# The last two experts of a routed layer run one after the other, with the final norm's left half multiplied early

**Profiler page.** How to read it: one execution, slowest core, us unless ns; L and a number is a source line. 1 busy time by engine, 2 the same in 40 slices (tenths; PEclk the granted TensorE clock), 3 DMA queues, 4 the chain that set the end, 5 groups by cost and what they waited for, 6 DMA issues and landing times.

```text
span 870.8 us, 12296 instructions
## 1 busy us (share of the span) xinstructions
PE 832.9 (96%) x4941; PEld 548.3 (63%) x4941; DVE 412.5 (47%) x616; ACT 278.4 (32%) x451; POOL 45.0 (5%) x79
## 2 busy tenths in 40 slices
PE   7999999999999999999999999999999999888984
PEld 7999999999999988886433444434443444233331
DVE  6866666667787755557164133322233222321217
ACT  5544444446777743442210211011110111001113
POOL 4000000001322400000000000000000000000000
PEclk9999999999999999999999999999999999999997
DMA  9555555557566378669999999999999999999993
GB/s 257 143 150 144 145 145 144 146 153 203 164 178 178 118 289 345 235 252 395 399 382 392 421 421 420 422 422 420 421 421 421 421 421 421 422 422 421 421 413 129
DMA packets 127792, 266.42 MB, mean 306 GB/s; under 512 B 9618, under 2 KB 93683, under 8 KB 103411
## 3 DMA queue, kind: packets, MB, share of 16 engines
q1 hardware_dynamic: 127570, 265.76, 81.5%
q10 hardware_dynamic: 178, 0.05, 0.0%
HBM read 263.69 MB, written 2.10 MB: 305 GB/s over the span
## 4 chain that ended last, share of the span: by engine, by line
PE 72%; issue 11%; DMA 11%; DVE 4%; ACT 1%; POOL 0%; POOLq 0%; SPq 0%; DVEq 0%; ACTq 0%
PE ps L1810 21%; PE ps L1827 10%; PE ps L1514 9%; PE ps L1515 9%; PE ps L1519 9%; PE ps L1837 4%; DMA w_late<-in_exp_w_up 3%; DMA w_slot<-in_exp_w_down 3%; DMA w_slot<-in_exp_w_up 3%; PE ps L1783 2%; DMA raw<-in_w_in 1%; PE ps L1592 1%; PE ps L1570 1%; PE ps L1590 1%; DVE h_res L1317 1%
## 5 line engine op out<-in xcount | busy, mean ns | idle before, releaser
L1810 PE MATMUL ps<-w_slot,x_t 128*64 128x512 f32 x960 | 239.5, 600 | 7.3 <-DMA w_slot<-in_exp_w_up 6.2
L1514 PE MATMUL ps<-xt_hi,w_hi 128*128 128x272 f32 (+1 forms) x640 | 163.8, 291 | 2.5 <-DVE xt_lo L966 2.5
L1515 PE MATMUL ps<-xt_lo,w_hi 128*128 128x272 f32 (+1 forms) x640 | 160.4, 286 | 0.0
L1810 PEld LDWEIGHTS ps<-w_slot,x_t 128*64 128x64 f32 x960 | 75.6, 136 | 127.6 <-issue 126.8
L954 DVE TENSOR_TENSOR w_lo<-raw,w_hi 128x2048 fp32r<-128x2048 f32 x56 | 127.8, 2286 | 40.8 <-ACT w_hi L694 40.6
L1304 DVE SCALAR_TENSOR_TENSOR h_res<-ps,gates,h_res 128x1024 f32<-128x1024 f32 x60 | 76.8, 1283 | 127.8 <-PE ps L1837 127.8
L694 ACT ACTIVATE w_hi<-raw 128x2048 fp32r<-128x2048 f32 x56 | 107.1, 1915 | 91.2 <-DMA raw<-in_w_in 51.2
L1514 PEld LDWEIGHTS ps<-xt_hi,w_hi 128*128 128x128 f32 x640 | 121.0, 189 | 6.0 <-issue 5.6
L1515 PEld LDWEIGHTS ps<-xt_lo,w_hi 128*128 128x128 f32 x640 | 120.9, 189 | 0.3
L1827 PE MATMUL ps<-w_slot,h_f 128*64 128x512 f32 x424 | 96.2, 598 | 8.1 <-DVE h_f L1336 7.8
L1519 PE MATMUL ps<-xt_hi,w_lo 128*128 128x272 f32 (+1 forms) x640 | 87.8, 285 | 0.0
(11 more groups left out here) (269 smaller groups left out, 841.6 us busy)
## 6 DMA issues: line engine op xcount, KB each, us to landing
w_slot<-in_exp_w_gate SPq DMA_DIRECT2D x62, 1024.0 KB, 17.9
w_slot<-in_exp_w_up SPq DMA_DIRECT2D x58, 1024.0 KB, 17.5
w_slot<-in_exp_w_down SPq DMA_DIRECT2D x53, 1024.0 KB, 19.0
raw<-in_w_in SPq DMA_DIRECT2D x40, 1024.0 KB, 5.7
raw<-in_w_out SPq DMA_DIRECT2D x16, 1024.0 KB, 5.0
w_late<-in_exp_w_up SPq DMA_DIRECT2D x6, 1024.0 KB, 17.6
w_late<-in_exp_w_down SPq DMA_DIRECT2D x4, 1024.0 KB, 22.9
w_slot<-in_exp_w_down SPq DMA_DIRECT2D x8, 512.0 KB, 21.4
```

The lines of the kernel that those rows point to most:

```text
L1514: eng.matmul(o, w_hi[s][:, k, :], act_hi[:, k, t0:], start=(k == 0), stop=False, skip_group_check=True)
L1515: eng.matmul(o, w_hi[s][:, k, :], act_lo[:, k, t0:], start=False, stop=False, skip_group_check=True)
L1810: ins = eng.matmul(ps[side * C:(side + 1) * C, bank, :], x(2 * j + c), w_slot[slots[side]][:, half, c * F:(c + 1) * F], start=(j + c == 0) ...
```

**Old kernel.**

- median of 3 runs: 873.22 us (872.91 to 873.39)
- time of the profiled execution: 872.53 us
- its span: 870.8 us
- PE / DVE / ACT busy over the span: 832.9 / 412.5 / 278.4 us
- mean granted TensorE clock: 0.992
- chain that ended last, by engine: PE 72%, issue 11%, DMA 11%, DVE 4%
- 1 MB down load, issue to landing: 19.0 us (median)

**Computes.**

```python
def hier_moe(x, rg_w, rg_b, re_w, re_b, w_gate, w_up, w_down):
    ...                      # gate: (n, 16), top-1 group of 4, then top-2 of its 4 experts
    y = jnp.zeros_like(xt)
    for e in range(N_EXPERTS):                       # 16 experts, D_MODEL 2048, D_EXPERT 512
        he = jax.nn.silu(xt @ w_gate[e]) * (xt @ w_up[e])
        y = y + gate[:, e:e + 1] * (he @ w_down[e])
    return y.reshape(shape)

def reference(...):
    ...                      # mixer: h = h + [RG-LRU || differential attention] @ w_out
        h = h + hier_moe(rmsnorm(h, norm2_g[l]), ...)
    out = rmsnorm(h, final_norm_g)                   # y * rsqrt(mean(y * y) + eps) * g
    return out[:, N_META:]                           # 256 tokens x 2048, float32
```

**Patch.** Expert 14 becomes a normal unit (hidden 14, down 14), its sums stand between the products of hidden 15, and expert 15 runs alone behind it; the loads come in that order. Its sums go left half first (`t` = 0, 1), then right half. The second copies of `back` and `h_f` go. VectorE multiplies both left quarters (`t` = 0 and 1) with the norm's weights right after their adds, ahead of the right half's remainder, and ScalarE scales both with the root; before, it was one quarter this way, and three on VectorE in one operation. The right quarter of `t` = 0 is made and stored in two pieces, so there are five stores.

```diff
--- before.py
+++ after.py
@@ -262,9 +262,8 @@
         tab = small("tab", [P, 2, N_TAB])
         tab_i = small("tab_i", [P, N_TAB + 1], I32)
         g2pc = small("g2pc", [P, KC])
-        sel, SEL_AT, _ = place("sel", [P, NT, QUAD, 2, C], F32R)
+        sel, _, _ = place("sel", [P, NT, QUAD, 2, C], F32R)
         sel_x = small("sel_x", [P, NT, 1, 2, C], F32R)
-        back_b = place("back_b", [P, TX], F32R, SEL_AT)[0]
         gates = small("gates", [P, NT, NE])
         tok = small("tok", [P, 2, QUAD, 2])
         tok_x = small("tok_x", [P, 1, 2])
@@ -276,7 +275,6 @@
         gu_sb, th, gu_t, h_f, back = region(TURNS, base[0], ("gu_sb", [P, F], F32), ("th", [P, FC, C], F32),
                                             ("gu_t", [P, FC, C], F32), ("h_f", [P, FC, C], F32),
                                             ("back", [P, TX], F32R))
-        h_f2 = small("h_f2", [P, FC, C])
         sg = small("sg", [P, 1])
 
 
@@ -353,11 +351,7 @@
 
         def number(k, j):
 
-            if k < A:
-                return PAIRS * k + j
-            if j < HID_PAIRS:
-                return PAIRS * A + HID_PAIRS * (k - A) + j
-            return PAIRS * A + 2 * HID_PAIRS + FC * (k - A) + j - HID_PAIRS
+            return PAIRS * k + j
 
         def load_no(k, j):
 
@@ -433,8 +427,7 @@
 
         OUT_BANKS = ((5, 6), (0, 1))
         LIST_BANK = 5
-        LAST_Y = (0, 7)
-        SUMS = {A: (5, 1, 3, 5), B: (1, 3, 5, 1)}
+        LAST_Y, LAST_SUMS = (3, 4), (5, 0)
         TURN_H, TURN_HALF, LOGITS = (3, 4), (4, 5), (7, 2)
         HEADS_FIRST = (2, 3, 0, 1)
 
@@ -570,19 +563,21 @@
                         at_least(eng, S.pair_used, before[n] + 1)
                     eng.dma_start(w_slot[slot_of[n]][:, b, :], wd_rows[B, f, :, b * D // 2:(b + 1) * D // 2])\
                        .then_inc(half_in[f] if b else slot_in[slot_of[n]], 16)
-            def store(t, j):
-                cs = slice(j * D // 2, (j + 1) * D // 2)
-                eng.dma_start(out_rows[:, t, cs], yout[:, t, cs]).then_inc(out_done, 16)
-
+            def store(t, c0, c1):
+                eng.dma_start(out_rows[:, t, c0:c1], yout[:, t, c0:c1]).then_inc(out_done, 16)
+
+            half = D // 2
             eng.wait_ge(yout_ready, 1)
-            store(0, 1)
+            store(0, half, half + F)
+            eng.wait_ge(yout_ready, 2)
+            store(0, half + F, D)
             eng.wait_ge(scaled, 1)
-            store(0, 0)
-            eng.wait_ge(yout_ready, 2)
-            store(1, 1)
+            store(0, 0, half)
             eng.wait_ge(yout_ready, 3)
-            store(1, 0)
-            eng.wait_ge(out_done, 16 * 2 * NT)
+            store(1, half, D)
+            eng.wait_ge(scaled, 2)
+            store(1, 0, half)
+            eng.wait_ge(out_done, 16 * 5)
 
         @block.gpsimd
         def _(eng):
@@ -882,7 +877,7 @@
                 if n == 1:
                     eng.wait_ge(rt_max, 2)
                     eng.activation(rt[:, 15, :, 6:11], rt[:, 15, :, 1:6], ACT.Exp).then_inc(rt_exp, 1)
-            for k in range(B):
+            for k in range(NE):
                 g, u = k // QUAD, k % QUAD
                 if k > 0:
                     y_high(S, k - 1)
@@ -904,9 +899,7 @@
                 hidden_out(S, k, tok[:, g % 2, u, 1:2], g + 1, 7 if k == 1 else 0, 2)
                 for n in sum(next_gathers(k), ()):
                     x_out(n)
-            hidden_out(S, B, tok[:, (QUADS - 1) % 2, QUAD - 1, 1:2], QUADS, 7, 2)
             eng.activation(stat[:, 93:94], stat[:, NH:NH + 1], ACT.Sqrt, scale=-1.0).then_inc(sqrt_set, 1)
-            y_high(S, A)
             for i in range(2):
                 if i == 0:
                     eng.wait_ge(y_half, 1)
@@ -924,9 +917,11 @@
                     eng.wait_ge(y_mean, t + 1)
                     eng.activation(stat[:, YRS + t:YRS + t + 1], stat[:, YSQ + 2 * t + 1:YSQ + 2 * t + 2], ACT.Sqrt,
                                    bias=stat[:, YMS + t:YMS + t + 1], scale=1.0 / D).then_inc(y_ms, 1)
-            eng.wait_ge(y_rstd, 1)
-            eng.wait_ge(by_gain, 1)
-            eng.activation(yout[:, 0, 0:D // 2], yout[:, 0, 0:D // 2], ACT.Copy, scale=stat[:, YRS:YRS + 1]).then_inc(scaled, 1)
+            for t in range(NT):
+                eng.wait_ge(y_rstd, t + 1)
+                eng.wait_ge(by_gain, t + 1)
+                eng.activation(yout[:, t, 0:D // 2], yout[:, t, 0:D // 2], ACT.Copy, scale=stat[:, YRS + t:YRS + t + 1])\
+                   .then_inc(scaled, 1)
 
         @block.vector
         def _(eng):
@@ -1443,52 +1438,43 @@
                 if u == QUAD - 1 and g + 2 < QUADS:
                     eng.wait_ge(S.x_gathered, GROUPS * (g + 2))
                     select_quad(g + 2)
-            eng.wait_ge(S.x_gathered, QUADS * GROUPS)
-            eng.tensor_scalar(back_b[:, :], tok_no[:, :], tok[:, (QUADS - 1) % 2, QUAD - 1, 0:1], None, ALU.is_equal)\
-               .then_inc(S.back_ready, 1)
-            swiglu(S, B, 2, h_f2)
-            y_low(S, A)
-
             def last_rest(i):
                 eng.wait_ge(S.y_hi_ready, B + i + 1)
                 eng.tensor_tensor(y_lo[:, i, :], ps[:, LAST_Y[i], :], y_hi[:, i, :].bitcast(F32), ALU.subtract)\
                    .then_inc(S.y_lo_ready, 1)
 
+            last_rest(0)
+            eng.wait_ge(fgain_out, 4)
             for m in range(4):
-                if m == 3:
-                    last_rest(0)
-                add(S, A, m, A, m // 2, m % 2, SUMS[A][m])
-            for m in range(4):
-                if m == 1:
-                    eng.wait_ge(fgain_out, 4)
-                    eng.wait_ge(S.added, 4 * B + 1)
-                    eng.tensor_tensor(yout[:, 0, 0:D // 2], h_res[:, 0, 0:D // 2], fgain[:, 0:D // 2], ALU.mult)\
-                       .then_inc(by_gain, 1)
+                t, i = m % 2, m // 2
+                if m == 2:
                     last_rest(1)
-                add(S, B, m, B, m % 2, m // 2, SUMS[B][m])
-                if m > 0 and m < 3:
-                    t = m - 1
-                    eng.wait_ge(y_sq, t + 1)
-                    eng.tensor_scalar(stat[:, YMS + t:YMS + t + 1], stat[:, YSQ + 2 * t:YSQ + 2 * t + 1], 1.0 / D, EPS,
+                add(S, B, m, B, t, i, LAST_SUMS[t])
+                if i == 0:
+                    eng.wait_ge(S.added, 4 * B + m + 1)
+                    eng.tensor_tensor(yout[:, t, 0:D // 2], h_res[:, t, 0:D // 2], fgain[:, 0:D // 2], ALU.mult).then_inc(by_gain, 1)
+                if m in (1, 2):
+                    eng.wait_ge(y_sq, m)
+                    eng.tensor_scalar(stat[:, YMS + m - 1:YMS + m], stat[:, YSQ + 2 * (m - 1):YSQ + 2 * (m - 1) + 1], 1.0 / D, EPS,
                                       ALU.mult, ALU.add).then_inc(y_mean, 1)
 
             def root_out(t):
                 eng.wait_ge(y_ms, t + 1)
                 eng.reciprocal(stat[:, YRS + t:YRS + t + 1], stat[:, YRS + t:YRS + t + 1]).then_inc(y_rstd, 1)
 
-            def whole(t, j):
-                cs = slice(j * D // 2, (j + 1) * D // 2)
-                eng.scalar_tensor_tensor(out=yout[:, t, cs], in0=h_res[:, t, cs], scalar=stat[:, YRS + t:YRS + t + 1],
-                                         in1=fgain[:, cs], op0=ALU.mult, op1=ALU.mult).then_inc(yout_ready, 1)
-
+            def whole(t, c0, c1):
+                eng.scalar_tensor_tensor(out=yout[:, t, c0:c1], in0=h_res[:, t, c0:c1], scalar=stat[:, YRS + t:YRS + t + 1],
+                                         in1=fgain[:, c0:c1], op0=ALU.mult, op1=ALU.mult).then_inc(yout_ready, 1)
+
+            half = D // 2
             eng.wait_ge(S.added, 4 * NE)
             root_out(0)
             eng.wait_ge(y_rstd, 1)
-            whole(0, 1)
+            whole(0, half, half + F)
+            whole(0, half + F, D)
             root_out(1)
             eng.wait_ge(y_rstd, 2)
-            whole(1, 1)
-            whole(1, 0)
+            whole(1, half, D)
 
         @block.tensor
         def _(eng):
@@ -1931,24 +1917,9 @@
                         for n in late:
                             gather(n)
 
-            def last_two():
-                unit_hidden(A)
-                eng.wait_ge(fgain_out, 4)
-                for j in range(HID_PAIRS):
-                    n = load_no(B, j - j % 2)
-                    if j % 2 == 0:
-                        arrived(n)
-                        arrived(n + 1)
-                    hidden(S, lambda kc: x_at(QUADS - 1, kc, QUAD - 1), 7, j, (slot_of[n], slot_of[n + 1]))
-                    if j == 1:
-                        turn(S, A, 2)
-                eng.wait_ge(S.h_ready, A + 1)
-                for f in range(FC):
-                    n = load_no(A, HID_PAIRS + f)
-                    arrived(n)
-                    down(S, f, slot_of[n])
-                    if f == 0:
-                        turn(S, B, 2)
+            def unit_last():
+                unit_hidden(B)
+                turn(S, B, 2)
                 eng.wait_ge(S.h_ready, B + 1)
 
```

(43 more changed lines are left out.)

**Forecast.** It took the weight stream at 421 GB/s, then a tail of dependent TensorE and VectorE work, to bound the kernel. The last add 4.9 us late, less 0.6 given back, made 4.3 us slower: 877.4 us, range 875.4 to 878.8.

**Outcome.** The edit cost 0.58% of the run time.

| | before | after |
|---|---|---|
| median | 873.24 us (872.91 to 873.54, 6 runs) | 878.22 us (876.67 to 880.65, 6 runs) |
| ratio | 1 | 1.0058, 95% interval 1.0046 to 1.0070 |
| profiled execution, time / span | 872.53 / 870.8 us | 879.23 / 877.4 us |

The changed kernel is slower by 5.0 us. The page, part 2, GB/s moved in 40 slices of the span: the expert weights stream at the same 421 GB/s as in the earlier trace rows; what follows the stream is longer.

The account below looks back on a forecast made before the run.

Parts of the forecast that it names:

- the time that comes back at the end: Behind the last add: an output quarter leaves VectorE, ScalarE scales two of 1.13 us; 0.6 us given back.
- The weight stream bounds the kernel up to the last loads: Expert weights stream at 421 GB/s, 29.9 us per expert; a tail on TensorE and VectorE follows.
- The hidden product of 15 ends near 847.7 us: On TensorE: expert 13's copy at 787.87 plus two units of 29.9 us gives 847.7, its down product 850.4.
- The down halves end 2.8 us late, near 859.2: TensorE stands empty 2.8 us, then eight down halves of 0.93 us and two sums of 0.66 end near 859.2.
- VectorE falls behind: VectorE's adds of expert 15 start near 856.8 and end at 866.4 instead of 861.5, 4.9 us late.
- it waits 0.9 us for the sum: In the tail, VectorE waits about 0.9 us for the sum behind the right half's remainder.
- the divided first store only starts earlier what isn't last: At the end of the kernel, splitting the store brings no gain, as the last quarter is ready near 870.1.
- The other way out that I had named: TensorE not held by the last landing, VectorE's work in its waits: only 1.3 us removed, near 871.4; faster 0.05.

**Why the prediction was right.**

The prediction was 877.4 us, 4.2 slower, in a range of 875.4 to 878.8; 878.22 was measured, 5.0 slower (ratio 1.0058, 1.0046 to 1.0070). The cause forecast is the one found; two terms were mis-sized by under 1 us and partly offset each other, and one reason, that for the time that comes back at the end, was wrong.

The main cause is the order of the last two experts. With the order changed alone the kernel took 877.19 us against 872.61 (ratio 1.0050); with the norm part changed alone 874.41 (ratio 1.0020). Of the order's cost, the empty time on TensorE between expert 15's hidden product and its down product is the largest piece: with that wait taken out of the changed kernel the ratio fell from 1.0058 to 1.0031, 2.4 us, and the stretch from the copy of 15's hidden values to the end of the down halves from 11.55 us (order alone) to 9.22.

Step by step:

- *The weight stream bounds the kernel up to the last loads, and a tail of dependent work follows.* So it was: 421 GB/s before and after. The kernel before kept expert 15's gate and up weights ahead of expert 14's down weights, so that while the turn and SwiGLU of 15 ran, TensorE had products of 14.
- *The hidden product of 15 ends near 847.7 us, worked out from expert 13's plus two units of 29.9 us.* ScalarE's copy behind it began at 848.80 in the changed kernel, and at 848.53, 848.93 and 848.50 with the order alone, the idle time filled and the remainder moved ahead of the second product: about 1 us late. This is the term that was too small. From the start of TensorE's work on the last pair to the copy it was 4.60 us in all four, where the forecast left 4.3 (843.4 to 847.7). The rest is that TensorE started on the pair at 843.9 to 844.3, in three of the four with no DMA wait ahead of it: it was no longer ahead of the stream.
- *Why it started later* is read from the traces, and no run isolates it. In the kernel before, TensorE waited 3.3 us for weights between 790 and 844 us; with the wait of expert 15 taken out, whose code is the changed kernel's up to the last pair, 0.9 us, as expert 14 now has empty time of its own (0.86 and 1.38 us). A fall of the clock then no longer fits in. All four traces above have one, behind the idle time of an expert in the stream, where 32 down matmuls took 8.60 to 8.83 us instead of 7.14. Counted from the first copy of hidden values, their last pair started after 418.9 to 419.5 us; the one trace of this order with no fall had it after 418.0. The kernel before used the load at this place in the stream after 418.6.
- *The down halves end 2.8 us late, near 859.2.* They ended at 860.05 to 860.47 where the clock behind the idle time was full, 3.6 to 4.1 late. From the copy to there it was 11.54 to 11.55 us against 11.5 forecast, so this piece was right and only its start was late. From the start of the last pair on it was 12.98 us before and 16.15 with the order changed alone: 3.17 longer. Without the idle time 2.33 of them are gone; the other 0.8 no run divides. Between these points TensorE now has 48 product matmuls and 3 sums instead of 40 and 5, and the turn besides.
- *The granted clock.* I had it full throughout. In the changed kernel's profiled execution it was 0.70 from 850 to 855 us, behind the empty time, and the stretch from the last pair to the end of the down halves took 17.84 us instead of 16.15: 1.7 us. With the same idle time the order alone and the kernel with the remainder moved were granted 1.00 there in their profiled executions. Filling the idle time with matmuls of no use gave 877.32 us (ratio 1.0051, 1.0035 to 1.0067), which doesn't stand clear of the changed kernel's. How much of the median the clock makes is open.
- *VectorE falls behind, as both products stand ahead of the remainder; it waits 0.9 us for the sum.* The wait was 0.91 us, and TensorE waited 3.15 us for the remainder. The last add ended 7.0 us late, 4.9 forecast; without the clock's fall in the tail it was 5.5 (867.04 us, in the kernel with the idle time filled). There the first add of expert 15 began at 857.86, 1.1 later than forecast, and from it to the end of the last add it was 9.2 us where the forecast had 9.6 (the terms it listed add up to 9.4).
- *0.6 us come back behind the last add, as an output quarter leaves VectorE; the divided first store only starts earlier what isn't last.* From the last add's end to the end it was 9.3 us before and 8.9 after: 0.4, and for another reason. The end followed the first store in every trace: 7.44 to 7.56 us from its issue to the end of the span, with four stores and with five. The first store was issued 1.82 and 1.81 us behind the last add where it is whole (the kernel before, the order alone) and 1.34 us behind it in the five kernels where it is divided. By these rows the 0.5 us between the two come from the divided store. The last quarter was ready 4.9 us before the end in the kernel before and 5.2 in the changed one, so its earlier readiness bought nothing that a row shows. No run takes the one without the other.
- *The norm part in sum.* From the last copy to the end the span took 14.39 us before, 14.32 with the order alone, 15.36 with the whole change. Moving the remainder ahead of the second product, and nothing else, gave 14.25: the early second product costs about 1.1 us where it stands. Up to the end of the last add alone it costs 1.5 us there (6.57 us from the last copy in the kernel with the idle time filled, 5.07 with the order alone) and 0.3 behind the remainder (5.37); the divided store hides 0.5 of either. The second scaling on ScalarE, which stayed, costs nothing that shows.

Summed: 3.2 us of order from the last pair on, 0.5 to 0.9 of later start and 1.0 of the norm part are 4.7 to 5.1, and 5.0 was measured. This is an estimate from one trace of each kernel, whose time lies up to 1 us from the median of its kernel, and it leaves out what the clock costs in the tail. The forecast's own sum, 4.9 - 0.6, gives 4.3 us; its 877.4 is 4.2 above the kernel before. The other way out that I had named, that VectorE's work would fall into its waits and only the removed output quarter would count, failed on both of its conditions.

**What to carry to other kernels.**

Where a weight stream ends the kernel, order the last loads by how long the chain behind each is: what needs a turn, an activation and a second product should land ahead of what needs one product, so that independent matmuls fill the wait. An operation brought forward on a busy engine is free only if it stands in a wait: the same 1.23 us product made the last add 1.5 us later ahead of the remainder that TensorE waited for, and 0.3 us later behind it. And where four or five stores follow one another at about 400 GB/s, look at when the first can leave before making the last one ready sooner.

**What the runs showed of the hardware.**

Three executions with the same idle time on TensorE (0.86 and 1.38 us with 0.66 us of transposes between) had different clocks behind it: 0.70 from 850 to 855 us in the changed kernel, 1.00 with the order alone and with the remainder moved; 24 down matmuls took 7.07 us in the first and 5.37 in the others.

Falls like this stand earlier too: at 791 us in the changed kernel (32 down matmuls 8.60 us) and with the order alone (8.83), near 823 us with the idle time filled (8.83) and with the remainder moved:

```profile
822.50 8.83 PE L1813 MATMUL ps<-w_slot,h_f 128*64 128x512 f32 x32 [1.38 <-DVE h_f L1331]
```

The traces of the kernel before, of the norm part alone and of the kernel without the wait have none there, and took 7.14 us. In the changed kernel the fall at 791 us was followed by only 0.52 us in which matmuls waited for a DMA between 800 and 850 us, where the kernel before had 2.2: a fall in the stream uses up the slack there, and in the tail there is none.

The four or five stores of the result, 2.1 MB, moved about 400 GB/s through most of their time and ended the program 7.44 to 7.56 us after the first was issued, in all seven traces.
